# Sample-state products of a gated-linear-attention decoder step, four sequences to a round on quarters of TensorE

### What does this kernel compute?

```python
def gla_recurrence(q, k, v, log_a, s0):
    # S_t = diag(exp(log_a_t)) S_{t-1} + k_t^T v_t ; o_t = q_t S_t (per head), in chunks of at most 64 tokens
...
    def step(S, inp):
        qb, kb, vb, lb = inp
        b = jnp.cumsum(lb, axis=2)
        b_mid = b[:, :, mid:mid + 1]
        b_last = b[:, :, -1:]
        o_inter = jnp.einsum('bhtk,bhkv->bhtv', qb * jnp.exp(b), S)
        att = jnp.einsum('bhtk,bhsk->bhts', qb * jnp.exp(b - b_mid), kb * jnp.exp(b_mid - b))
        att = jnp.where(mask, att, 0.0)
        o = o_inter + jnp.einsum('bhts,bhsv->bhtv', att, vb)
        S_new = jnp.exp(b_last)[:, :, 0, :, None] * S + jnp.einsum(
            'bhsk,bhsv->bhkv', kb * jnp.exp(b_last - b), vb)
        return S_new, o
...
def hybrid_layer(h, p_l, s0, ...):
    a = rmsnorm(h, g_mix)
    z = a @ w_in
    q, k, v, r, alow, u, vg = split_cols(z, IN_SIZES)
...
    o, s_new = gla_recurrence(q, k, v, log_a, s0)
    o = rmsnorm(o.astype(h.dtype), g_gla_norm)
    o = o.reshape(Bn, T, GLA_WIDTH) * jax.nn.silu(r)
    # the other half of the width: chunked gMLP spatial gating -> m
...
    h = h + jnp.concatenate([o, m], axis=-1) @ w_out
    # then the SwiGLU channel mixer and the per-layer embedding
```

### Which lines change?

The 16 sequences are taken in an order in which entry n is sequence `4 * (n % 4) + n // 4`; so a round of four entries has one sequence in each quarter (32 tokens) of the tile. The query products of a round use 32 columns of `qTm` for each of its four sequences, which writes 32 rows of the output; there are four rounds in place of 16 single sequences, with as many matmuls in all. The key-value products take 32 rows of `ktm` and of the values for one sequence, two sequences in turn to a step, one half of the heads to a step, so there are 16 steps of four matmuls in place of 16 of four. `ktm` is made four times in place of 16, `qTm` is filled four times, and a small reduction makes the row masks `ET4`. There are four bf16 state buffers in place of two. States are loaded in pairs after every second store, and the products stand in other places among the dense projections.

```diff
@@ -168,7 +168,8 @@
     m.s0f = [at(k, [128, 4, 256], F32) for k in (0, 4, 8, 14)]
     m.qTm = [at(12 + i, [128, 4, 128], BF16) for i in range(2)]
     m.o_s = at(0, [128, 1024], F32)
-    m.s0b = [at(187, [128, 4, 256], BF16), at(185, [128, 4, 256], BF16)]
+    m.s0b = [at(k, [128, 4, 256], BF16) for k in (187, 185, 34, 179.84375)]
+    m.ET4 = m.pcol[:, 0:4]
     m.ktm = [at(184, [128, 512], BF16), at(183, [128, 512], BF16)]
     m.attbs = at(182, [128, 4, 128], BF16)
 
@@ -226,6 +227,11 @@
     m.Wpg3 = [m.catO[:, 5:9, :, :].rearrange("p t k j -> p (t k j)").rearrange("p (k n) -> p k n", k=8),
               m.catM[:, 5:9, :, :].rearrange("p t k j -> p (t k j)").rearrange("p (k n) -> p k n", k=8)]
     return m
+
+
+def seq(n):
+
+    return 4 * (n % 4) + n // 4
 
 
 def slot_of(t):
@@ -439,30 +445,38 @@
         transposes(tb(b), [m.kT[:, c, (t0 + u) * 128:(t0 + u + 1) * 128] for u in range(2) for c in range(4)]).then_inc(
             ps.mark("ktok", t0), 1)
 
-    def sample_q(*seqs):
-        for i in seqs:
-            if i == 0:
-                for hh in range(2):
-                    take(BANK["o"][hh], "o", 8, hh)
-            pe.wait_ge(s.dve_smp, s.dve_smp.at("qTm", i))
-            pe.wait_ge(s.act_smp, s.act_smp.at("s0b", i))
-            for h in range(4):
-                mm = nc.tensor.matmul(ps.ap[BANK["o"][h // 2]][:, (h % 2) * 256:(h % 2 + 1) * 256], lhsT=m.qTm[i % 2][:, h, :],
-                                      rhs=m.s0b[i % 2][:, h, :], start=i == 0 and h % 2 == 0, stop=False)
-            mm.then_inc(s.pe_used.mark("qs", i), 1)
-
-    def sample_kv(*seqs):
-        for i in seqs:
-            pe.wait_ge(s.act_smp, s.act_smp.at("ktm", i))
-            pe.wait_ge(s.act_v, s.act_v.at(8, 0))
-            pe.wait_ge(s.act_v, s.act_v.at(8, 1))
-            for h in range(4):
-                if h % 2 == 0:
-                    bank = take(BANK["kv"][h // 2], "kv", i, h // 2)
-                mm = nc.tensor.matmul(bank[:, (h % 2) * 256:(h % 2 + 1) * 256], lhsT=m.ktm[i % 2][:, h * 128:(h + 1) * 128],
-                                      rhs=m.vtoks[:, h * 256:(h + 1) * 256], start=True, stop=True)
-                if h % 2 == 1:
-                    mm.then_inc(ps.mark("kv", i, h // 2), 1)
+    def sample_q(rnd):
+
+        for hh in range(2):
+            if rnd == 0:
+                take(BANK["o"][hh], "o", 8, hh)
+        pe.wait_ge(s.dve_smp, s.dve_smp.at("qTm", rnd))
+        for j in range(4):
+            pe.wait_ge(s.act_smp, s.act_smp.at("s0b", 4 * rnd + j))
+        for h in range(4):
+            for j in range(4):
+                rows = slice(32 * j, 32 * j + 32)
+                mm = nc.tensor.matmul(ps.ap[BANK["o"][h // 2]][rows, (h % 2) * 256:(h % 2 + 1) * 256],
+                                      lhsT=m.qTm[rnd % 2][:, h, rows], rhs=m.s0b[j][:, h, :],
+                                      start=rnd == 0 and h % 2 == 0, stop=False)
+        mm.then_inc(s.pe_used.mark("qs", rnd), 1)
+
+    def sample_kv(k):
+
+        rnd, pair, hh = k // 4, k % 4 // 2, k % 2
+        ns = (4 * rnd + 2 * pair, 4 * rnd + 2 * pair + 1)
+        pe.wait_ge(s.act_smp, s.act_smp.at("ktm", rnd))
+        pe.wait_ge(s.act_v, s.act_v.at(8, 0))
+        pe.wait_ge(s.act_v, s.act_v.at(8, 1))
+        banks = [take(BANK["kv"][u], "kv", ns[u], hh) for u in range(2)]
+        for a in range(2):
+            h = 2 * hh + a
+            for u in range(2):
+                rows = slice(32 * (2 * pair + u), 32 * (2 * pair + u) + 32)
+                mm = nc.tensor.matmul(banks[u][:, a * 256:(a + 1) * 256], lhsT=m.ktm[rnd % 2][rows, h * 128:(h + 1) * 128],
+                                      rhs=m.vtoks[rows, h * 256:(h + 1) * 256], start=True, stop=True)
+                if a == 1:
+                    mm.then_inc(ps.mark("kv", ns[u], hh), 1)
 
     def sample_o():
         pe.wait_ge(s.dve_smp, s.dve_smp.at("attbs"))
@@ -671,46 +685,50 @@
     sample_q(0)
     sample_kv(0)
     alow("m1")
-    keys("m0", 0, 1)
-    sample_q(1)
+    keys("m0", 0)
+    sample_kv(1)
+    keys("m0", 1)
     decay("m1")
-    sample_kv(1)
     keys("m0", 2)
-    sample_q(2)
     sample_kv(2)
     keys("m0", 3)
+    sample_kv(3)
     queries("m0", 0)
-    sample_q(3)
-    sample_kv(3)
     ktok_tr("m0", 0)
-    queries("m0", 1, 2)
-    sample_q(4)
+    queries("m0", 1, 2, 3)
+    sample_q(1)
     sample_kv(4)
-    queries("m0", 3)
     keys("m1", 0)
-    sample_q(5)
+    ktok_tr("m0", 1)
     sample_kv(5)
-    ktok_tr("m0", 1)
-    keys("m1", 1, 2)
-    sample_q(6)
+    keys("m1", 1)
     sample_kv(6)
+    keys("m1", 2)
+    sample_kv(7)
     keys("m1", 3)
-    queries("m1", 0)
-    sample_q(7)
-    sample_kv(7)
-    queries("m1", 1, 2)
-    sample_q(8)
+    queries("m1", 0, 1, 2)
+    sample_q(2)
     sample_kv(8)
     queries("m1", 3)
-    for i in range(9, 16):
-        t = i - 8
-        values(t, 1)
-        sample_q(i)
-        sample_kv(i)
-        if t < 7:
-            values(t, 0)
+    sample_kv(9)
+    values(1, 1)
+    sample_kv(10)
+    values(1, 0)
+    sample_kv(11)
+    values(2, 1, 0)
+    values(3, 1, 0)
+    sample_q(3)
+    sample_kv(12)
+    values(4, 1)
+    sample_kv(13)
+    values(4, 0)
+    sample_kv(14)
+    values(5, 1)
+    sample_kv(15)
+    values(5, 0)
     sample_o()
-    values(7, 0)
+    values(6, 1, 0)
+    values(7, 1, 0)
     gates_r(8, 0, 1)
     ktok_tr("m1", 0)
     for t in range(8):
@@ -967,25 +985,27 @@
                 for c in range(4):
                     used(s.dve_kq, "k", "s", c)
                     used(s.dve_kq, "q", "s", c)
+            elif i < 4:
+                bank("S", 1)
             else:
-                used(s.pe_used, "qs", i - 2)
+                used(s.pe_used, "qs", i // 4 - 1)
             used(s.ld_st[i % 4], i)
-            nc.scalar.copy(out=m.s0b[i % 2], in_=m.s0f[i % 4]).then_inc(s.act_smp.mark("s0b", i), 1)
+            nc.scalar.copy(out=m.s0b[i % 4], in_=m.s0f[i % 4]).then_inc(s.act_smp.mark("s0b", i), 1)
 
     def kte_copy():
         src = bank("kte")[:].bitcast(BF16)
         nc.scalar.copy(out=m.ktoks, in_=src[:, 0:512]).then_inc(s.act_smp.mark("ktoks", drains=("kte",)), 1)
 
-    def ktm(*seqs):
-        for i in seqs:
+    def ktm(*rounds):
+        for i in rounds:
             if i < 2:
                 for c in range(4):
                     used(s.dve_kq, "q", "s", c)
                 act.wait_ge(s.act_smp, s.act_smp.at("ktoks"))
-                act.wait_ge(s.pool_init, s.pool_init.at("ET"))
+                act.wait_ge(s.dve_smp, s.dve_smp.at("ET4"))
             else:
-                bank("kv", i - 2, 1)
-            nc.scalar.activation(out=m.ktm[i % 2], in_=m.ktoks, func=AF.Copy, scale=m.ET[:, i:i + 1]).then_inc(
+                bank("kv", 4 * (i - 2) + 3, 1)
+            nc.scalar.activation(out=m.ktm[i % 2], in_=m.ktoks, func=AF.Copy, scale=m.ET4[:, i:i + 1]).then_inc(
                 s.act_smp.mark("ktm", i), 1)
 
     def ktok_copy(t0):
@@ -1262,44 +1282,44 @@
     xt_copy(7)
     kte_copy()
     ktm(0, 1)
+    s0b(1)
+    s0b(2)
+    s0b(3)
     first_decay()
     e_keys("m0")
-    s0b(1)
+    v_copy(0, 1)
     e_queries("m0")
-    v_copy(0, 1, 0)
+    v_copy(0, 0)
     alow("m1")
-    s0b(2)
-    ktm(2)
     for c in range(4):
         log_a("m1", c)
     log_b("m1")
-    s0b(3)
-    ktm(3)
     s0b(4)
-    ktm(4)
+    s0b(5)
     e_keys("m1")
-    s0b(5)
-    ktm(5)
     ktok_copy(0)
     s0b(6)
-    ktm(6)
+    s0b(7)
     e_queries("m1")
     tile_decay()
-    s0b(7)
-    ktm(7)
+    ktm(2)
     ktok_copy(2)
     s0b(8)
-    ktm(8)
     s0b(9)
-    ktm(9)
-    for i in range(9, 16):
-        t = i - 8
-        v_copy(t, 1)
-        if i < 15:
-            s0b(i + 1)
-            ktm(i + 1)
-            v_copy(t, 0)
-    v_copy(7, 0)
+    s0b(10)
+    s0b(11)
+    ktm(3)
+    v_copy(1, 1, 0)
+    v_copy(2, 1)
+    s0b(12)
+    s0b(13)
+    v_copy(2, 0)
+    v_copy(3, 1)
+    s0b(14)
+    s0b(15)
+    v_copy(3, 0)
+    for t in (4, 5, 6, 7):
+        v_copy(t, 1, 0)
     head_norms(8)
     silu_r(8, 0)
     silu_r(8, 1)
@@ -1611,17 +1631,25 @@
                                 in1=m.dsm.rearrange("p c i -> p (c i)").unsqueeze(2).to_broadcast([128, 64, 8]),
                                 op=ALU.mult).then_inc(s.dve_smp.mark("kTe"), 1)
 
-    def sample_q(*seqs):
-        for i in seqs:
-            q = m.qTm[i % 2]
+    def round_rows():
+
+        dve.wait_ge(s.pool_init, s.pool_init.at("ET"))
+        dve.wait_ge(s.act_dec, s.act_dec.at("ek", "p0", 3))
+        nc.vector.reduce_sum(out=m.ET4, in_=m.ET.rearrange("p (j r) -> p r j", j=4), axis=AX.X).then_inc(
+            s.dve_smp.mark("ET4"), 1)
+
+    def sample_q(*rounds):
+        for i in rounds:
+            q = m.qTm[i % 2].rearrange("p h (j c) -> p h j c", j=4)
             if i >= 2:
                 used(s.pe_used, "qs", i - 2)
-                nc.vector.memset(q[:, :, 8 * (i - 2):8 * (i - 1)], 0.0).then_inc(s.dve_smp.mark("qTm clear", i), 1)
```

(81 more changed lines are left out.)

### What did one profiled run look like?

The page is one execution under the profiler, slowest core; times in us unless marked ns, Lnnn a source line. Parts: engine busy times, 40 slices in busy tenths (PEclk is TensorE's granted clock), DMA queues, the critical chain, the costliest instruction groups (busy, mean ns, idle before and its releaser), DMA issues.

```text
span 1808.5 us, 26424 instructions; the slowest of 8 cores (1804.6 to 1808.5 us)
## 1 busy us (share of the span) xinstructions
PE 1763.8 (98%) x9845; PEld 940.9 (52%) x9940; DVE 786.9 (44%) x1215; ACT 505.2 (28%) x935; POOL 134.0 (7%) x139
## 2 busy tenths in 40 slices
PE   5999999999999999999999999999999999999997
PEld 3465545544544566555555555565646464644443
DVE  6655425825523511332424141505150515168886
ACT  5645335645622410000000000000000000007787
POOL 1002221222000000000000000000000000000001
PEclk9999999999999999999999999999999999999999
DMA  9951497175565262525243343425243343566432
GB/s 262 243 129 36 156 217 141 36 147 96 172 164 93 35 107 50 91 47 93 47 79 62 67 74 57 84 47 90 51 75 66 66 75 54 90 117 142 98 87 93
DMA packets 66772, 177.91 MB, mean 98 GB/s; under 512 B 27476, under 2 KB 28884, under 8 KB 62808
## 3 DMA queue, kind: packets, MB, share of 16 engines
q0 software_dynamic: 28960, 108.60, 35.8%
q1 hardware_dynamic: 37400, 67.10, 11.6%
q10 hardware_dynamic: 288, 0.52, 0.1%
HBM read 259.90 MB, written 18.87 MB: 154 GB/s over the span
## 4 chain that ended last, share of the span: by engine, by line
PE 93%; DMA 2%; DVE 2%; issue 1%; ACT 1%; SPq 0%; DVEq 0%; ACTq 0%; POOLq 0%
PE pf L282 90%; DMA arena<-xp 2%; PE pf L287 1%; DMA arena<-w_k 1%; PE pf L462 0%; DVE arena L1835 0%; PE pf L390 0%; PE pf L450 0%; PE pf L520 0%; PE pf L342 0%; DVE arena L1706 0%; SPq L2426 0%; PE pf L483 0%; DVE arena L1913 0%; PE pf L484 0%
## 5 line engine op out<-in xcount | busy, mean ns | idle before, releaser
L282 PE MATMUL pf<-arena 128*128 128x512 bf16 (+2 forms) x8809 | 1688.3, 352 | 9.5 <-ACT arena L934 1.5
L282 PEld LDWEIGHTS pf<-arena 128*128 128x128 bf16 x8904 | 866.3, 98 | 805.1 <-issue 18.1
L1825 DVE TENSOR_TENSOR arena<-pf,arena 128x384 bf16<-128x384 f32 x132 | 73.6, 558 | 606.8 <-PE pf L282 606.8
L1126 ACT ACTIVATE arena<-pf 128x384 bf16<-128x384 f32 x132 | 64.7, 490 | 894.6 <-PE pf L282 894.6
L1835 DVE TENSOR_TENSOR arena<-pf,arena 128x512 f32<-128x512 f32 x396 | 271.6, 691 | 64.4 <-DVE arena L1835 49.4
L2295 POOL DMA_DIRECT2D arena<-w_f x44 | 30.9, 702 | 670.0 <-PE pf L282 641.0
L287 PE MATMUL pf<-arena 128*128 128x128 bf16 x556 | 42.2, 230 | 19.3 <-DVE arena L1483 8.8
L287 PEld LDWEIGHTS pf<-arena 128*128 128x128 bf16 x556 | 36.7, 103 | 28.4 <-issue 22.9
L1483 DVE SCALAR_TENSOR_TENSOR arena<-arena 128x2048 bf16<-128x2048 f32 x17 | 39.9, 2350 | 19.8 <-ACT arena L868 19.8
L1795 DVE TENSOR_TENSOR arena<-pf,arena 128x512 f32<-128x512 f32 x36 | 24.8, 690 | 50.8 <-PE pf L282 50.8
L2338 POOL TENSOR_TENSOR arena<-arena 128x1024 f32<-128x1024 f32 x16 | 30.5, 1905 | 138.6 <-ACT arena L973 138.6
(11 more groups left out here) (169 smaller groups left out, 827.6 us busy)
## 6 DMA issues: line engine op xcount, KB each, us to landing
arena<-w_f POOLq DMA_DIRECT2D x44, 1024.0 KB, 12.3
arena<-w_f POOLq DMA_DIRECT2D x11, 2048.0 KB, 15.8
arena<-xm SPq DMA_DIRECT2D x18, 1024.0 KB, 11.4
arena<-w_tok POOLq DMA_DIRECT2D x8, 2048.0 KB, 24.8
arena<-xp SPq DMA_DIRECT2D x8, 1024.0 KB, 18.1
arena<-st SPq DMA_DIRECT2D x16, 512.0 KB, 5.5
sso<-arena SPq DMA_DIRECT2D x16, 512.0 KB, 3.3
arena<-w_out POOLq DMA_DIRECT2D x4, 2048.0 KB, 22.1
```

The lines of the kernel that those rows point to most:

```text
L282: mm = nc.tensor.matmul(o, lhsT=lhs(k), rhs=rhs(k), start=k == 0, stop=k == nk - 1)
L1126: nc.scalar.activation(out=m.sg[q % 2][:, 0:n], in_=src[:, 0:n], func=AF.Silu).then_inc(s.act_sg.mark(u, c, gi, drains=("f1", u, c, gi, 0) ...
L1825: nc.vector.tensor_tensor(out=m.hT[fb % 2][:, j, t0 * 128:t1 * 128], in0=src[:, 0:n], in1=m.sg[q % 2][:, 0:n], op=ALU.mult).then_inc(s.dve ...
```

### How long did it take before?

| what | value |
|---|---|
| median of 3 runs | 1811.05 us (1809.73 to 1811.12) |
| the profiled execution's own time | 1809.6 us |
| its span, slowest core / fastest core | 1808.5 / 1804.6 us |
| mean granted TensorE clock of the cores | 0.994 to 0.997 |
| TensorE matmul busy | 1763.8 us, 98% of the span |
| VectorE, ScalarE, GpSimd busy | 44%, 28%, 7% |
| chain that ended last | PE 93%, DMA 2%, DVE 2% |
| stretch with the sample products | 157.4 to 282.1 us of the span |
| conversion of one state to bf16 (ScalarE) | 1.04 us each, 16 of them |
| decay of one state (GpSimd) | 1.90 us each, 16 of them |
| addition of one half state (VectorE) | 0.69 us each, 32 of them |
| one record of the decay product (f32, 17 rows, L342), TensorE | 587 ns, median of 40 |

### What was predicted before the run?

TensorE was taken as the bound in the stretch of the sample products. A gain of 7.5 us against waits of about 5, 2 and 1 us left about nothing, -1 us with milder waits: 1810 us, range 1802 to 1817.

### Faster or slower?

New time over old: 1.0062, so slower.

The changed kernel takes 1820.99 us (median of 4 runs, 1820.72 to 1823.39) against 1810.95 us before: a ratio of 1.0062, with a 95% interval of 1.0046 to 1.0078. It is 10 us slower. In the profiled executions the span of the slowest core goes from 1808.5 to 1819.5 us.

What follows compares the result with a forecast made beforehand.

Steps and rivals of the forecast that it cites:

- TensorE sets the end in this stretch: In the stretch of the sample products TensorE is the bound, busy nearly without a gap.
- Which round would wait: Last round's states are stored and loaded beside the gates' weight loads: a wait of about 5 us on TensorE.
- a chain of one addition, one store, one load and two conversions: Between rounds: about 12 us where transfers are quick, 19 us beside gate weight loads, against 13.8 us of dense blocks.
- The gain of the quarters: Sample products on TensorE: 128 products at 0.056 us each take 7.2 us, 6.8 us less; gain put at 7.5 us.
- waits of 2 us in the third round: Third round falls partly beside the gates' weight loads, so its states come late: a wait of about 2 us.
- 1 us from VectorE's scans: VectorE's scans hold back an early step of the sample products: some 1 us of waiting.
- The strongest way to the slower side: Weight loads delay store and load in both late rounds: 13 us of waits in all, 1816 us; slower had chance 0.27.

### Why was the prediction wrong?

The prediction was 1810 us with a range of 1802 to 1817, about no change; the measured time is 1821 us. The cause of the loss is one delay: the last round's query products on TensorE start 15 us late, because the states of that round are still being stored and loaded beside the two 2 MB loads of out-gate weights. With these loads moved behind the sample work, the stores ahead of that round landed after 3.5 us in place of 12.9 and this wait was gone altogether. With the gate loads left where they were, and only that round and its conversions put behind four more dense blocks, the stores stayed as slow, but the wait fell from 12.5 to 0.3 us and the median from 1821.0 to 1809.4 us.

- **TensorE sets the end in this stretch.** Right: what TensorE lost at the last round came out at the end. The spans grew by 11.0 us; the late start of 15 us, and 1.5 us for slower products behind it, less 4.8 us gained by the query products, make 11.7 us.
- **Which round would wait was right: the last one, beside the gate weights.** How long was the step that failed. The forecast was 5 us there, from a chain of one addition, one store, one load and two conversions of 19 us against 13.8 us of dense work. Measured from the start of the addition (235.1 us) to the start of the round (263.7 us), the chain took 28.6 us: 1.29 us for the addition, 6.98 us until SyncE, which was waiting for the stores ahead, issued the stores, 12.66 us until a buffer was free again and the last loads could follow, and 7.67 us for loads and conversions. So the forecast had put the 7 us until the issue at nothing, and the store at 8.2 us in place of 12.7. The durations were taken from the kernel before, where one store and one load at a time ran beside the gate weights (8.2 and 7.5 us). The changed kernel stores and loads in pairs, two pairs in a row within the same gate loads, and the median store landed after 12.9 us.
- **Where the wait shows.** Of the 12.5 us, 10.2 us stand at a dense block ahead of the round. ScalarE's program has the conversions of two states ahead of the copy out of PSUM that frees this block's bank, so a state that came late held dense work too. By this trace the round itself would have started no earlier with the copies first, since its last conversion waited for its load until 262.5 us.
- **The gain of the quarters was put at 7.5 us, for all 128 products.** Too large. Sixteen query products on quarters of columns take 0.55 us and on the full array 1.74 us: 4.8 us in four rounds. The key-value products on quarters of rows gain nothing: a step and the dense block behind it take 3.88 us, and 3.89 us on the full array. The forecast took the spacing of a run of eight transposes for single steps of four products between dense blocks of another shape. The Trainium skill, on the page "TensorEngine Tiling (Array Packing)", section "Key Properties", says that a change of the tiling mode drains TensorE. The trace agrees in so far as the dense block ahead of such a step lasts 0.1 us longer (3.56 us, against 3.47 ahead of transposes on the full array); the drain itself isn't seen in a row. Whether the kind of quarter or the shortness of the step decides isn't shown, as no run has the one without the other.
- **The pace of issue was not the cause.** With the second pair of stores issued ahead of the first pair of loads, 6 us earlier, the kernel took 1823.5 us: the loads then landed after 16.2 us in place of 8.0, and the chain was no shorter. The Trainium skill's "DMA: Bandwidth & Descriptors", section "Queues, rings and completion order", says that each DMA engine takes turns between the queues that have work for it. The traces agree in so far as a store landed after 3.5 us with the gate loads moved away, and after 12.9 us beside them; the turns themselves are in no row.
- **Which gate load.** With only the second load moved the wait was 4.8 us and the time 1812.1 us. The second, issued at 226.8 us and under way for 28 us, made most of the wait. The rest is put down to the first one, beside whose tail the stores held the next loads for 8.6 us, against 3.0 us with both moved.
- **The forecast waits of 2 us in the third round and 1 us from VectorE's scans are not in the slowest core's time.** There both of the middle rounds start without a wait, and TensorE's one wait for VectorE in this stretch was 0.8 us, where the kernel before had 1.2. On other cores the third round did wait, 2.7 us on core 2 and 1.9 us on core 5.
- **The strongest way to the slower side was named rightly**, weight loads that delay stores and loads, but sized at 1816 us: 13 us of waits in two rounds, less a gain of 7.5 us. The delay of 15 us came in one round, and the gain was 4.8 us. It also left out the clock: after 10 us of idleness the mean granted clock in the next block was 0.62, against 0.98 before. That block took 5.8 us in place of 3.6, most of which the wait behind it would have taken anyway; the last round and the block behind it cost 1.5 us more than at full clock.
- **Gate loads couldn't simply be put later.** In the kernel before, the same two loads issued after the last decay cost 22 us (1832.7 us), because the gate projections then waited 20 us for them. They cost the changed kernel a wait of 6.7 us there (1814.5 us).

What stays open: whether the changed kernel without its wait is faster than the one before. With the last round four dense blocks later its profiled execution took 1806.2 us, its timed ones 1806.1 to 1813.6, a ratio of 0.9995 to the kernel before (0.9980 to 1.0009).

### What carries over to other kernels?

When buffers are taken in rounds, the distance that counts is from the last release in a round to the first use in the next, and the transfers in between have to be priced in the new bunching, with the wait until they can be issued, and beside what else the queues carry at that moment, not by the median of single transfers before. Work that covers the worst round can be moved there, since the others had work enough. A conversion that waits for a transfer also holds what stands behind it in its engine's program. Here sixteen products in a run on quarters of columns paid; four on quarters of rows between two dense blocks paid nothing.

### What did the runs show of the hardware?

- Quarters of columns: 16 products of 128x256 with 32 columns each took 0.55 us, or 0.034 us each, against 0.109 us with 128 columns. Quarters of rows, four products at a time between dense blocks, gained nothing (3.88 and 3.89 us with the block behind them). A dense block ahead of a step on quarters lasted 0.1 us longer than one ahead of work on the full array (3.56 and 3.47 us).
- Stores of 512 KB landed after 3.5 us with no gate load beside them, and after 12.9 us, in pairs, beside the gate loads (medians of four).
- After 16.8 us of idleness TensorE's next block of 16 products took 5.85 us at a mean granted clock of 0.61. After 4.8 us of idleness the next block took 6.0 us at 0.59, with the query round ahead of it at 0.50, the lower level (1.2 GHz). At 1.00 (2.4 GHz) such a block takes 3.6 us.
